# State sums of a hybrid attention and SSD layer: fp32 matmuls of whole operands in place of three fp32r matmuls of high and low parts

## What was changed

The state sums of blocks 0 to 2 become four fp32 matmuls of `btok` and `xw`, as block 3 had them already, in place of twelve fp32r matmuls of their high and low parts. The high and low parts of both are no longer made, by any engine, and `accumulate` no longer waits for them. Their buffers and signals are gone.

```diff
                 pair = (GROUPS * b + g) % 2
-                if b < LAST:
-
-                    pe.wait_ge(*xlo_ready.at(sum(k in SPLIT_POOL for k in XSPLIT[b, g])))
-                    pe.wait_ge(*xsplit_ready.at(sum(k in SPLIT_DVE for k in XSPLIT[b, g])))
-                    for c in range(NT):
-                        mm = three(bank_o[:, :], btok_hi[:, pair, c, :], btok_lo[:, pair, c, :], xw_hi[:, c, :],
-                                   xw_lo[:, c, :], c == 0, c == NT - 1)
-                else:
-                    for c in range(NT - OT):
-                        mm = pe.matmul(bank_o[:, :], btok[:, pair, c, :], xw[:, c, :], start=(c == 0),
-                                       stop=(c == NT - OT - 1))
+                n = NT if b < LAST else NT - OT
+                for c in range(n):
+                    mm = pe.matmul(bank_o[:, :], btok[:, pair, c, :], xw[:, c, :], start=(c == 0), stop=(c == n - 1))
                 mm.then_inc(*summed.done())
...
-            def xw_high(key):
-
-                act.wait_ge(*taken.at(TURN[key] + 1))
-                ch = slice(P * (key[3] - 2), P * (key[3] - 2) + P)
-                act.activation(xw_hi[:, :, ch], xw[:, :, ch], ACT.Copy).then_inc(*xhi_ready.done())
-
...
-                    if due(n, 3) in SPLIT_POOL:
-                        xw_high(due(n, 3))
                     conv_in(key)
...
-                    if b == LAST:
-                        dve.tensor_copy(flat(btok, 3), bank_x[:, 0:3 * P]).then_inc(*taken.done())
-                        return
-                    dve.tensor_copy(flat(btok_hi, NT), bank_x[:, :]).then_inc(*done_link())
-                    after_link()
-                    dve.tensor_tensor(flat(btok_lo, NT), bank_x[:, :], flat(btok_hi, NT).bitcast(F32), ALU.subtract
-                                      ).then_inc(*taken.done())
+                    n = NT if b < LAST else 3
+                    dve.tensor_copy(flat(btok, n), bank_x[:, 0:n * P]).then_inc(*taken.done())
                     return
...
                 ins.then_inc(*taken.done())
-                if key in SPLIT_DVE:
-                    dve.wait_ge(*taken.at(TURN[key] + 1))
-                    dve.tensor_copy(xw_hi[:, :, ch], xw[:, :, ch]).then_inc(*done_link())
-                    after_link()
-                    dve.tensor_tensor(xw_lo[:, :, ch], xw[:, :, ch], xw_hi[:, :, ch].bitcast(F32), ALU.subtract
-                                      ).then_inc(*xsplit_ready.done())
-
...
-            def xw_low(key):
-
-                pool.wait_ge(*xhi_ready.at(SPLIT_POOL.index(key) + 1))
-                ch = slice(P * (key[3] - 2), P * (key[3] - 2) + P)
-                pool.tensor_tensor(xw_lo[:, :, ch], xw[:, :, ch], xw_hi[:, :, ch].bitcast(F32), ALU.subtract
-                                   ).then_inc(*xlo_ready.done())
-
...
-                    if due(TILE[key], 3) in SPLIT_POOL:
-                        xw_low(due(TILE[key], 3))
                     next_split(key)
```

More of the change, by code:

```diff
@@ L143 @@
 TILES = [key for key in UNITS if key[0] == "x"]
-SPLIT_DVE = [key for key in TILES if key[1] < LAST and key[3] == 5]
-SPLIT_POOL = [key for key in TILES if key[1] < LAST and 2 <= key[3] < 5]
-XSPLIT = {(b, g): TILES[0:TILES.index(("x", b, g, 5)) + 1] for b in range(LAST) for g in range(GROUPS)}
 TILE = {key: n for n, key in enumerate(TILES)}
@@ L227, in program @@
         btok = place("btok", [P, 2, NT, P])
-        btok_hi = place("btok_hi", [P, 2, NT, P], F32R, at=base[0] - 4 * 2 * NT * P)
         o_state = base[0]
@@ L237, in program @@
         xw = place("xw", [P, NT, HG * HD])
-        xw_lo = place("xw_lo", [P, NT, HG * HD], F32R, at=o_xw)
         merged = place("merged", [P, 2, OWN], at=o_xw)
-        xw_hi = place("xw_hi", [P, NT, HG * HD], F32R, at=base[0])
         ys_hi = place("ys_hi", [P, 4, OWN], F32R)
@@ L283, in program @@
         trg = place("trg", [P, 2, HALO])
-        btok_lo = place("btok_lo", [P, 2, NT, P], F32R)
         ident = place("ident", [P, P])
@@ L366, in program @@
         scaled_ready, rows_summed = Signal("scaled_ready"), Signal("rows_summed")
-        xhi_ready, xsplit_ready = Signal("xhi_ready"), Signal("xsplit_ready")
         hi_ready, hf_ready, hstd_ready, lstd_ready, dt_parts, wexp_ready, ecs_ready = (Signal(n) for n in (
@@ L387, in program @@
                                 "out_ready", "dve_chain"))
-        lo_ready, hlo_ready, sdec_ready, odec_ready, y2_ready, gate_done, ra_ready, vz_ready, gate_summed, xlo_ready = (
+        lo_ready, hlo_ready, sdec_ready, odec_ready, y2_ready, gate_done, ra_ready, vz_ready, gate_summed = (
             Signal(n) for n in ("lo_ready", "hlo_ready", "sdec_ready", "odec_ready", "y2_ready", "gate_done",
-                                "ra_ready", "vz_ready", "gate_summed", "xlo_ready"))
+                                "ra_ready", "vz_ready", "gate_summed"))
         w_landed = [Signal(f"w_landed{n}", 16) for n in range(SLOTS)]
```

## The program it belongs to

```python
xdt = x * dt[..., None]                       # x: conv + SiLU of projected columns
a_cs = jnp.cumsum(adt, axis=-1)
decay_to_end = jnp.exp(a_cs[..., -1:] - a_cs)
chunk_states = jnp.einsum('bclgn,bcghl,bclghp->bcghpn', bc, decay_to_end, xdt)
chunk_decay = jnp.exp(a_cs[..., -1])
def step(state, inp):
    s_new, dec = inp
    return state * dec[..., None, None] + s_new, state
y_off = jnp.einsum('bclgn,bcghpn,bcghl->bclghp', cc, states_in, jnp.exp(a_cs))
```

## The kernel as it stood

| | before |
|---|---|
| time, median of 3 runs | 1018.58 us (1017.64 to 1028.28) |
| profiled execution's own time | 1016.54 us |
| its span, slowest core | 1014.9 us (cores: 1010.6 to 1014.9) |
| busy over the span: PE, DVE, ACT, POOL | 891.8, 796.3, 466.4, 588.1 us |
| mean granted TensorE clock, core 7 | 0.975 |

### Profiler output for the unedited kernel

One profiled execution on the slowest core, in us unless ns is written; L12 is line 12 of the kernel. 1 busy time (PEld: TensorE's weight loads), 2 busy tenths in 40 slices (PEclk: granted clock), 3 DMA queues, 4 the chain that ended last, 5 costly groups with the idle time before them and its releaser, 6 DMA issues. The chain is left out here.

```text
span 1014.9 us, 13530 instructions; the slowest of 8 cores (1010.6 to 1014.9 us)
## 1 busy us (share of the span) xinstructions
PE 891.8 (88%) x4936; PEld 759.5 (75%) x4936; DVE 796.3 (78%) x1200; ACT 466.4 (46%) x807; POOL 588.1 (58%) x307
## 2 busy tenths in 40 slices
PE   0479889989899989899989899899899878989985
PEld 0357777767687778677778698788687778988975
DVE  5869867898987899987896834977869856888854
ACT  2457544542544553544552435436345244555541
POOL 1647965633555544555544585674665785586552
PEclk9999999998999999999999999999999998999978
DMA  8692211342221242211323553443442353444441
GB/s 269 234 314 85 63 62 51 110 136 63 83 63 47 84 165 63 83 63 47 92 77 104 129 162 108 142 125 104 128 142 84 125 166 96 143 136 126 143 152 59
DMA packets 38610, 117.46 MB, mean 116 GB/s; under 512 B 3440, under 2 KB 12944, under 8 KB 37008
## 3 DMA queue, kind: packets, MB, share of 16 engines
q1 hardware_dynamic: 30176, 112.37, 35.4%
q10 hardware_dynamic: 8368, 4.23, 1.7%
HBM read 115.50 MB, written 1.08 MB: 115 GB/s over the span
## 5 line engine op out<-in xcount | busy, mean ns | idle before, releaser
L1829 POOL TENSOR_TENSOR w_lo<-w_raw,w_hi 128x1024 fp32r<-128x1024 f32 x166 | 407.5, 2461 | 296.4 <-ACT w_hi L883 296.1
L554 PE MATMUL ubank<-h_hi,w_hi 128*128 128x512 f32 (+3 forms) x944 | 347.9, 369 | 0.0
L556 PE MATMUL ubank<-h_hi,w_lo 128*128 128x512 f32 (+3 forms) x944 | 340.2, 360 | 0.0
L555 PE MATMUL ubank<-h_lo,w_hi 128*128 128x512 f32 (+3 forms) x944 | 339.8, 360 | 0.0
L556 PEld LDWEIGHTS ubank<-h_hi,w_lo 128*128 128x128 f32 x944 | 181.6, 192 | 26.6
L555 PEld LDWEIGHTS ubank<-h_lo,w_hi 128*128 128x128 f32 x944 | 182.4, 193 | 24.4 <-issue 0.5
L554 PEld LDWEIGHTS ubank<-h_hi,w_hi 128*128 128x128 f32 x944 | 182.3, 193 | 24.6 <-issue 0.5
L883 ACT ACTIVATE w_hi<-w_raw 128x1024 fp32r<-128x1024 f32 x166 | 173.9, 1053 | 45.4 <-PE ubank L556 35.7
L1390 DVE SCALAR_TENSOR_TENSOR conv<-ubank,prm,conv 128x509 f32<-128x509 f32 (+2 forms) x192 | 143.7, 749 | 21.0 <-ACT hist L1030 14.6
L1025 ACT ACTIVATE conv<-ubank,prm 128x512 f32<-128x512 f32 x64 | 49.5, 773 | 151.1 <-PE ubank L556 151.1
L1419 DVE SCALAR_TENSOR_TENSOR conv<-th,conv 128x512 f32<-128x512 f32 x64 | 99.6, 1556 | 0.0
(11 more groups left out here) (245 smaller groups left out, 1535.9 us busy)
## 6 DMA issues: line engine op xcount, KB each, us to landing
w_raw<-w_tiles SPq DMA_DIRECT2D x166, 512.0 KB, 3.6
ada_w<-w_ada SPq DMA_DIRECT2D x12, 1024.0 KB, 18.0
xn<-x SPq DMA_DIRECT2D x4, 2048.0 KB, 11.8
csb<-cs_dram ACTq DMA_DIRECT2D x8, 512.0 KB, 5.8
res<-x SPq DMA_DIRECT2D x1, 1024.0 KB, 9.4
out<-res SPq DMA_DIRECT2D x2, 512.0 KB, 2.7
w_raw<-w_tiles SPq DMA_DIRECT2D x4, 128.0 KB, 2.2
lng<-ln_g SPq DMA_DIRECT2D x1, 512.0 KB, 6.2
```

The costliest lines, as they stand in the source:

```text
L554: pe.matmul(out_ap, a_hi, m_hi, start=first, stop=False)
L555: pe.matmul(out_ap, a_hi, m_lo, start=False, stop=False)
L556: return pe.matmul(out_ap, a_lo, m_hi, start=False, stop=last)
L1829: pool.tensor_tensor(w_lo[:, l % SLOTS, 0:n], w_raw[:, l % SLOTS, 0:n], w_hi[:, l % SLOTS, 0:n].bitcast(F32), ALU.subtract).then_inc(*lo_r ...
```

## Expected

TensorE was taken to bound blocks 0 to 2, with about 29 us idle. About -21 us of waits and +8.2 us of fp32 work gave -13 us: 1006 us, range 999 to 1016.

## Measured

The kernel now needs 2.4% less time.

| | before | after |
|---|---|---|
| time, median | 1018.36 us (1017.30 to 1028.37, 10 runs) | 994.70 us (993.68 to 1049.99, 9 runs) |
| ratio | | 0.9761, 95% interval 0.9734 to 0.9788 |
| profiled execution's own time | 1016.54 us | 993.96 us |
| its span, slowest core | 1014.9 us | 992.3 us (cores: 986.7 to 992.3) |
| busy: PE, DVE, ACT, POOL | 891.8, 796.3, 466.4, 588.1 us | 891.8, 752.5, 446.1, 540.8 us |

The change saves 24 us. 1006 us had been forecast, with 999 to 1016 as the range: the sign was right, the size was half of what came. (Of every kernel some executions take longer, with a lower granted clock on the cores of one die; the ratios leave out those that are clearly so, such as the 1049.99 us.)

The account below looks back on a forecast made before the run.

Parts of the forecast that it names:

- What the fp32 sums cost: State sums, blocks 0 to 2: four fp32 matmuls 3.44 us against 2.76 for twelve split ones, twelve times: +8.2 us.
- How much of TensorE's waiting goes: TensorE's 29 us idle, 118 to 547 us: 5.2 us low-part wait and 15 to 17 of 22.7 us go.
- Why it goes: VectorE's removed splits, 2.6 us a group (31 us), precede most waits; ScalarE's and GpSimd's splits don't hold TensorE up.
- The clock "should hardly move": Granted clock, 0.96 to 0.99 between 118 and 547 us, was expected to hardly change.
- The other side: Waits belong to bursts the splits don't feed: 5 us or less goes, fp32 costs 8 us, clock falls: about 1024 us.

## Looking back

### Why the direction was right, the gain twice as large, and the cause another engine

The main cause of the measured 24 us is that GpSimd no longer makes the low parts of x. With its subtractions put back alone, the kernel took 1014.6 us against 994.7, and its cores a mean of 20.1 us more (mean core span, the mean over the 8 cores of the time from the first to the last instruction). VectorE's splits put back alone cost 10.6 us of mean core span (1002.8 us as the kernel's time), ScalarE's copies 4.2 us (1002.8 us too, with some cores later than the rest), ScalarE's and GpSimd's splits together 22.0 us. Against these stands the fp32 form of the sums: with all splits kept it made the cores 8.0 us slower than before, and twelve fp32r matmuls a sum in the kernel without splits made them 7.3 us faster. From the fp32 sums with all splits (1021.3 us mean core span) VectorE's splits take 9.9 us away, the other two engines' 21.3, all of them 31.9: nearly the sum of the two, and with the 8.0 us for the fp32 form the measured -23.9.

**What the fp32 sums cost: right.** The forecast read 0.86 us for an fp32 matmul of 512 columns in block 3 and 0.69 us for three fp32r ones, so 8.2 us for the twelve sums; measured 8.0 and 7.3 us as mean core span in the two runs just named, and 7.0 us as TensorE's work between before and after (length of the state blocks, which are blocks 0 to 2, less idle time and less what the clock lost). The Trainium skill, "FP8 and Floating Point Precision", "TensorE Precision Notes", has true fp32 as four passes through the array; by the trace, 0.86 us against 0.23 us for an fp32r one, that agrees.

**How much of TensorE's waiting goes: right in size, by luck.** Forecast were about 21 us less; on the mean of the cores the idle time of TensorE in the state blocks went from 29.8 to 8.3 us, 21.5 less. But the forecast put these 21 us down to VectorE's own splits, and with these put back alone only 5.8 us of idle time returned.

**Why it goes: wrong.** The forecast credited the 2.6 us of splits a group that VectorE loses, said to stand just ahead of most of the waits, and said that ScalarE's and GpSimd's splits don't hold TensorE up. With VectorE's splits back, TensorE's waits for a taken tile stayed at 7.0 us on the slowest core, as in the kernel after, against 22.7 before; its idle time was 14.1 us on the mean core, 5.8 over the kernel after. With GpSimd's subtractions alone the idle time was 20.2 us, 11.9 over it. None of TensorE's waits names GpSimd; but VectorE works beside GpSimd, and TensorE waits for VectorE. With GpSimd's subtractions alone VectorE was busy 772.7 us in place of 752.5 (slowest cores) for the same 1164 instructions.

How that comes about is seen at the end of block 0. VectorE's four scans, running sums of the decays, took 3.05 us in the kernel after and 3.85 us when GpSimd's 512-column subtraction ran beside them. So three sums of a single column came 0.80 us later and ran beside a subtraction of the weights that the kernel has in any case: 2.63 us in place of 0.51. That made VectorE 2.94 us later and TensorE's wait 2.92 us longer. At the ends of blocks 1 and 2 the scans and sums were stretched the same way, and TensorE's waits behind them were 3.36 and 3.18 us in place of 2.62 and 0.35. The groups had shown it before the change, in these lines (118 to 547 us, core 7; busy us, mean ns):

```profile
L1419 DVE SCALAR_TENSOR_TENSOR conv<-th,conv 128x512 f32<-128x512 f32 x44 | 67.7, 1538 | 0.0
L1344 DVE TENSOR_TENSOR_SCAN dtmp<-ones,dtmp 32x128 f32<-32x128 f32 x12 | 12.1, 1064 | 0.0
L1354 DVE TENSOR_TENSOR sfx<-dtmp,sfx 32x1 f32<-32x1 f32 x7 | 6.6, 944 | 0.2
```

The scans have a mean of 1064 ns against 385 ns for the quickest, and the SiLU product of 512 columns (the first line) 1538 ns against 0.68 us where GpSimd was idle. (The SiLU product's mean did not fall with the change, 1626 ns after: GpSimd still splits the weights beside it. What fell were the scans, to 800 ns, and the suffix sums, from 944 to 148 ns.) That the waits in mid-block come the same way is likely, but wasn't traced; nor was the way of ScalarE's 4.2 us. The Trainium skill, "GPSIMD Engine Reference", "Specifications", has GpSimd sharing its SBUF interfaces with VectorE, with contention for, among others, VectorE instructions of two SBUF inputs. The trace agrees: the stretched scans, sums and SiLU products read two SBUF operands, while the taps, which read PSUM and one SBUF operand, kept their 2.3 us for three beside the same GpSimd instruction.

**The clock "should hardly move": wrong, and the missing part of the gain.** The mean granted clock, 0.96 to 0.99 by stage, looked like nothing to win. In stretches of 2 us it was 1.00 almost everywhere and 0.50 for 3 to 7 us in a few places, most of them behind TensorE's long waits. Summed as (1 - granted clock) x 2 us over the state blocks, the kernel before lost 12.8 us to that on the mean core, the kernel after 3.4 us: 9.4 us that the forecast didn't have. With 21.5 us less waiting and 7.0 us more work it makes the 23.9; work is here what remains, so the check is that it comes out near the forecast's 8.2. How much of such a loss is real time was tried on the kernel before: 60 needless matmuls put into six of its long waits brought it to 1012.2 us, from the 1018.1 us of its executions beside it. With 13.9 us more work, the idle time was 10.2 us less and the loss to the clock 8.2 us less (4.6 in place of 12.8), -4.5 us of mean core span. So a good half of the clock's 8.2 us came back as time; the rest became waits for VectorE. What the 9.4 us would have been worth by themselves in the change is not shown beyond that. The Trainium skill, "TensorE: Matmul & The Clock Gate", "What's actually happening", has the clock of an array that was idle at half; by the trace, the 3.15 and 1.88 us waits near 219 and 228 us were followed by 0.50, that agrees.

**The other side.** The forecast's strongest way to a slower kernel was that the waits don't hang on the splits and only the fp32 cost stays, 1024 us. The fp32 sums with all splits kept took 1025.5 us, so that cost was sized rightly; but the waits did hang on the splits, most of them on another engine's.

### What to carry to other kernels

Where TensorE waits for VectorE, count what GpSimd does at the same time as a cost of VectorE: compare an instruction's mean with its minimum, and look up which GpSimd instruction ran beside the slow ones. Value a long wait of TensorE (here 2 us and more) at its length and at a part of what the granted clock loses behind it, here about half; read the clock in stretches of 2 us, since means over a stage hide it. A sum that lands on the right size of one term doesn't prove its cause: put each engine's part back by itself.

### What the runs showed of the hardware that was not expected

- A VectorE instruction with two SBUF operands can last as long as the GpSimd instruction beside it, however small it is. In the kernel after, adding three columns took 2.24 us beside a 2.39 us subtraction of GpSimd; the median of that instruction is 0.16 us. Timeline of VectorE and GpSimd, core 6:

```profile
354.35 2.39 POOL L1792 TENSOR_TENSOR w_lo<-w_raw,w_hi 128x1024 fp32r<-128x1024 f32 x1 [2.02 <-ACT w_hi L866]
354.52 2.24 DVE L1360 TENSOR_TENSOR conv<-conv,edge 128x3 f32<-128x3 f32 x1 [0.24 <-DVE sfx L1329]
```

- The half clock comes after some waits of about 2 us and not after others: a wait of 2.13 us at 456 us on core 7 before was followed by about 3.5 us near 0.50, one of 2.12 us at 304 us was not. It also came without a long wait: on five cores of the kernel after it was at half from about 507 us; on core 6 TensorE had waited 0.35 us there and then run the small matmuls of the decays, 32 columns each.
- Needless matmuls can make a kernel faster: 14 us of them, put where TensorE waits anyway, saved 6 us of 1018.
